# A mixture-of-experts stage: gate and up products in three one-pass terms with the tokens stationary, 32 blocks in fixed order, results scattered to token order

## The edit

- `project_output`: slot entries become pairs (token row; row in a result plane, that is the token, plus 1048 for its second expert). The first 32 blocks are the first 128-slot row of experts 0 to 31, in that order; only blocks beyond a first one go through the search. The weights of blocks 0 and 1 are asked for without waiting for the router. SP loads the 32 fixed rows of the table directly, POOL gathers up to 16 more; POOL gathers x for blocks 0 and 1. `dest` is gone.
- `experts`: gate and up stand side by side in one 512-wide moving operand, cut in `w_hi` (ScalarE, a copy to fp32r) and `w_lo` (VectorE, a subtraction), 8 pieces per block, each held once; x is cut likewise and stationary. 24 one-pass products of 512 columns replace the 64 instructions. The hidden rows come out with tokens on partitions, so 2 more transposes and a copy follow. The product with w_down of block b-1 is done in body b. Bodies: an even number, at least 32.
- Result rows leave through POOL's indirect DMA with bounds check, straight to `planes` in token order; empty slots move nothing (one lane of empty slots goes to a spare row).
- `combine`: 9 plain loads by SP, all asked for at the start into 9 buffers; stores of the outputs follow on the same queue.
- `project_input`: the 33 clearing stores are gone.

```diff
@@ project_input @@
-                with pool.Fori(2 * ROWS // P, BLOCKS) as b:
-                    pool.dma_start(d["expert_out"][bass.ds(b * P, P), :].rearrange("p (x n) -> p x n", n=P),
-                                   zero[:].unsqueeze(1).to_broadcast([P, D // P, P])).then_inc(zeroed, 16)
@@ project_output @@
-                sp.wait_ge(experts_found, 1)
-                load_expert(k, sp, 0, 0)
-                sp.wait_ge(first_asked, 1)
-                load_down(k, sp, 0, 0)
-                load_expert(k, sp, 1, 1)
-                load_down(k, sp, 1, 1)
+                for e in range(2):
+                    load_expert(k, sp, e, e)
+                for e in range(2):
+                    load_down(k, sp, e, e)
+                sp.wait_ge(scattered, 16 * 2 * NT)
+                sp.dma_start(slots[0][:], d["slot_token"].rearrange("(e q) o -> e (q o)", e=EXPERTS)[:, 0:2 * P]).then_inc(slots_loaded, 16)
...
-                link(V.tensor_scalar(k.turns[:], incl[0:1, EXPERTS - 1:EXPERTS], -4.0, None, ALU.add))
+                link(V.tensor_scalar(k.turns[:], incl[0:1, EXPERTS - 1:EXPERTS], float(EXPERTS - 3), None, ALU.add))
@@ experts: SP @@
+                    if ahead > 1:
...
+                        sp.wait_ge(lo_made, b * KD + KD)
+                        sp.sem_inc(load_due, 1)
+                        sp.dma_start(raw[:, i, 0, :], wg_d[bass.ds(e, 1)]...).then_inc(w_loaded[i], 16)
+                        sp.dma_start(raw[:, i, 1, :], wu_d[bass.ds(e, 1)]...).then_inc(w_loaded[i], 16)
+                    if ahead and after(b, 1):
...
+                        sp.wait_ge(y_done, b)
+                        sp.dma_start(wd[:, 1 - i, :], wd_d[bass.ds(e, 1)]...).then_inc(d_loaded[1 - i], 16)
@@ experts: POOL @@
+                def store(b, i):
...
+                    pool.wait_ge(y_kept, b + 1)
+                    pool.sem_inc(store_due, 1)
+                    nc.gpsimd.indirect_dma_start(out=d["planes"], out_offset=bass.IndirectOffsetOnAxis(ap=to[i][:, 0:1], axis=0),
+                                                 in_=y[i][:], in_offset=None, bounds_check=2 * ROWS, oob_is_err=False).then_inc(stored[i], 16)
+                def body(b, i, ahead):
+                    if ahead > 1:
+                        gather(b + 2, i)
+                    if after(b, 1):
+                        store(b - 1, 1 - i)
@@ experts: TensorE @@
+                def gate_up(b):
+                    pe.wait_ge(x_lo, b + 1)
+                    if after(b, 1):
+                        pe.wait_ge(h_done, b)
+                    pe.sem_inc(turn_due, 1)
+                    for c in range(KD):
+                        pe.wait_ge(lo_made, b * KD + c + 1)
+                        pe.sem_inc(turn_due, 1)
+                        nc.tensor.matmul(gu[:], xT_hi[:, c, :], w_hi[:, c, :], start=(c == 0), stop=False)
+                        nc.tensor.matmul(gu[:], xT_lo[:, c, :], w_hi[:, c, :], start=False, stop=False)
+                        nc.tensor.matmul(gu[:], xT_hi[:, c, :], w_lo[:, c, :], start=False, stop=(c == KD - 1)).then_inc(used, 1)
+                def body(b, i, ahead):
+                    gate_up(b)
+                    if ahead:
+                        turn_x(b + 1, 1 - i)
+                    if after(b, 1):
+                        down(b - 1, 1 - i)
+                    turn_h(b)
@@ experts: ScalarE @@
+                def keep_hi(b, i):
+                    act.wait_ge(w_loaded[i], (b - i) * 16 + 32)
+                    for c in range(KD):
+                        if after(b, 1):
+                            act.wait_ge(used, b * KD + c + 1 - KD)
+                        nc.scalar.copy(w_hi[:, c, :].rearrange("p (j f) -> p j f", j=2), raw[:, i, :, c * DE:(c + 1) * DE]).then_inc(hi_made, 1)
                 def body(b, i, ahead):
                     if ahead:
+                        keep_hi(b + 1, 1 - i)
+                    act.wait_ge(used, b * KD + KD)
+                    nc.scalar.activation(act_g[:], gu[:, 0:DE], ACT.Silu).then_inc(silu_done, 1)
                     if ahead:
+                        keep_x(b + 1)
+                    if after(b, 1):
+                        keep_y(b - 1, 1 - i)
@@ experts: VectorE @@
                 def body(b, i, ahead):
+                    if ahead:
+                        make_lo(b + 1, 1 - i)       # 8 subtractions, each behind hi_made
                     dve.wait_ge(silu_done, b + 1)
...
+                    nc.vector.tensor_tensor(h[:], act_g[:], gu[:, DE:], ALU.mult).then_inc(h_done, 1)
                     if ahead:
+                        make_x_lo(b + 1)            # one subtraction, 128x1024
+                    dve.wait_ge(h_turned, b + 1)
...
+                    nc.vector.tensor_copy(hT[:].rearrange("p c t -> p (c t)"), hps[:, 0:DE]).then_inc(h_kept, 1)
@@ combine @@
+                for t, (r0, n) in enumerate(TILES):
+                    sp.dma_start(y[t][0:n], d["planes"][0:2 * ROWS].rearrange("(j r) n -> r j n", j=2)[r0:r0 + n]).then_inc(loaded[t], 16)
+                    if t == 0:
+                        sp.dma_start(nf[:], d["norm_final"].partition_broadcast(P)).then_inc(nf_loaded, 16)
```

More of the change, by code:

```diff
@@ L2618, in turns @@
+        hi_made, lo_made, used = (s.sem(f"ex_{n}") for n in ("hi_made", "lo_made", "used"))
+        x_turned, x_hi, x_lo, silu_done, h_done, h_turned, h_kept, y_done, y_kept = (
+            s.sem(f"ex_{n}") for n in ("x_turned", "x_hi", "x_lo", "silu_done", "h_done", "h_turned", "h_kept", "y_done", "y_kept"))
+        LEAST, MOST = (EXPERTS - 4) // 2, (BLOCKS - 4) // 2
         def turns(eng, body):
-            more = eng.value_load(k.turns[0:1, 0:1], min_val=(2 * ROWS // P - 4) // 2, max_val=TURNS)
+            more = eng.value_load(k.turns[0:1, 0:1], min_val=LEAST, max_val=MOST)
@@ L2635, in fixed, with after @@
             return isinstance(b, int)
+        def after(b, n):
+            return not fixed(b) or b >= n
         with nc.Block() as block:
@@ new lines, in body @@
+                def body(b, i, ahead):
[3 more added lines that the diff above has]
+                        store(b - 1, 1 - i)
+                more = turns(pool, body)
+                store(more * 2 + 3, 1)
+                pool.wait_ge(stored[0], more * 16 + 32)
+                pool.sem_inc(store_due, 1)
+                pool.wait_ge(stored[1], more * 16 + 32)
+                pool.sem_inc(store_due, 1)
+            @block.tensor
@@ L2733, in _ @@
-            @block.scalar
-            def _(act):
-                def body(b, i, ahead):
-                    act.wait_ge(gu_done, b + 1)
-                    if not fixed(b) or b >= 2:
-                        act.wait_ge(h_done, b - 1)
-                    nc.scalar.activation(act_g[:, i, :], gu[:, i, 0, :], ACT.Silu).then_inc(silu_done, 1)
-                    if ahead:
-                        keep_x(act, nc.scalar.copy, 0, x_kept_a, b + 1, 1 - i)
-                    keep_y(act, nc.scalar.copy, 0, y_kept_a, b, i)
-                keep_x(act, nc.scalar.copy, 0, x_kept_a, 0, 0)
-                turns(act, body)
+                        keep_hi(b + 1, 1 - i)
@@ L2747, in _, with make_lo @@
+                    act.wait_ge(used, b * KD + KD)
+                    nc.scalar.activation(act_g[:], gu[:, 0:DE], ACT.Silu).then_inc(silu_done, 1)
+                    if ahead:
+                        keep_x(b + 1)
+                    if after(b, 1):
+                        keep_y(b - 1, 1 - i)
+                keep_hi(0, 0)
+                keep_x(0)
+                more = turns(act, body)
+                keep_y(more * 2 + 3, 1)
             @block.vector
             def _(dve):
+                def make_lo(b, i):
+                    for c in range(KD):
+                        dve.wait_ge(hi_made, b * KD + c + 1)
+                        nc.vector.tensor_tensor(w_lo[:, c, :].rearrange("p (j f) -> p j f", j=2), raw[:, i, :, c * DE:(c + 1) * DE],
+                                                w_hi[:, c, :].bitcast(F32).rearrange("p (j f) -> p j f", j=2), ALU.subtract).then_inc(lo_made, 1)
```

302 lines of the change are left out of this document (142 added, 160 removed).

## What the kernel has to compute

```
xb = h[tok]                                              # 128 x 1024, empty slots unused
y  = (silu(xb @ w_gate[e]) * (xb @ w_up[e])) @ w_down[e] # 1024->256, 1024->256, 256->1024
out[tok] += y * slot_weight
y_prompt, y_sample = rms_norm(x + out, norm_final)
```

## Baseline

| what | value |
| --- | --- |
| median of three timed executions | 2638.27 us |
| profiled execution, span from first to last instruction | 2634.8 us |
| TensorE matmul busy | 2423.4 us, 92% |
| VectorE, ScalarE, POOL busy | 44%, 33%, 25% |
| last stages | `project_output` to about 2161 us, `experts` to about 2586 us, `combine` to the end |
| moved over the span | 390.22 MB |

### Its profile

One profiled execution on the slowest core, in us unless ns is written; L12 is line 12 of the kernel. 1 busy time (PEld: TensorE's weight loads), 2 busy tenths in 40 slices (PEclk: granted clock), 3 DMA queues, 4 the chain that ended last, 5 costly groups with the idle time before them and its releaser, 6 DMA issues. The chain is left out here.

```text
span 2634.8 us, 48106 instructions
## 1 busy us (share of the span) xinstructions
PE 2423.4 (92%) x19566; PEld 1899.0 (72%) x19566; DVE 1170.0 (44%) x2273; ACT 857.8 (33%) x1783; POOL 659.4 (25%) x705
## 2 busy tenths in 40 slices
PE   6999999999799999699999998899989959999991
PEld 5999999999688888445666665666653538888871
DVE  6375664332257776335555555444442441111115
ACT  5157741141123232225455554344421111111112
POOL 0220000011145555133333331444420120010103
PEclk9999999999789999799999999899999969999996
DMA  4572233334344533310000000767636038999876
GB/s 144 167 241 72 89 104 105 112 127 142 104 131 114 150 96 95 113 45 25 26 25 26 25 25 20 274 238 279 242 120 226 33 119 287 320 329 319 320 278 218
DMA packets 184202, 390.22 MB, mean 148 GB/s; under 512 B 35489, under 2 KB 127045, under 8 KB 163118
## 3 DMA queue, kind: packets, MB, share of 16 engines
q1 hardware_dynamic: 148509, 236.82, 27.3%
q0 software_dynamic: 35504, 150.71, 15.7%
HBM read 306.54 MB, written 89.85 MB: 150 GB/s over the span
## 5 line engine op out<-in xcount | busy, mean ns | idle before, releaser
L136 PE MATMUL pi_acc<-hT_hi,pi_w_hi 128*128 128x352 f32 (+1 forms) x1152 | 378.3, 328 | 0.0
L136 PE MATMUL pi_acc<-hT_lo,pi_w_hi 128*128 128x352 f32 (+1 forms) x1152 | 371.3, 322 | 0.0
L136 PE MATMUL pi_acc<-hT_hi,pi_w_lo 128*128 128x352 f32 (+1 forms) x1152 | 371.3, 322 | 0.0
L136 PEld LDWEIGHTS pi_acc<-hT_hi,pi_w_hi 128*128 128x128 f32 x1152 | 217.2, 189 | 4.0 <-issue 3.8
L136 PEld LDWEIGHTS pi_acc<-hT_lo,pi_w_hi 128*128 128x128 f32 x1152 | 217.0, 188 | 4.0 <-issue 3.8
L136 PEld LDWEIGHTS pi_acc<-hT_hi,pi_w_lo 128*128 128x128 f32 x1152 | 216.9, 188 | 0.0
L1657 PE MATMUL at_sc<-at_keyT,at_qT 96*128 96x512 f32 (+5 forms) x480 | 161.1, 443 | 3.2 <-POOL at_qT L1587 2.3
L1913 ACT ACTIVATE at_p<-at_sc,at_nm 16x16 f32<-16x16 f32 (+5 forms) x144 | 100.7, 699 | 155.4 <-DVE at_nm L1776 154.3
L2704 PEld LDWEIGHTS ex_gu<-ex_xT,wg 128*128 128x128 f32 x1056 | 132.8, 201 | 19.7 <-issue 19.7
L1774 DVE TENSOR_REDUCE at_mx<-at_sc 16x1 f32<-16x16 f32 (+5 forms) x144 | 101.3, 704 | 95.8 <-PE at_sc L1661 94.8
L2429 PE MATMUL po_acc<-po_w,po_mix 128*128 128x512 f32 (+1 forms) x288 | 128.5, 600 | 10.3 <-DMA po_w<-w_out 10.3
(11 more groups left out here) (498 smaller groups left out, 4624.2 us busy)
## 6 DMA issues: line engine op xcount, KB each, us to landing
wg<-w_gate SPq DMA_DIRECT2D x33, 1024.0 KB, 6.0
wu<-w_up SPq DMA_DIRECT2D x33, 1024.0 KB, 8.2
wd<-w_down SPq DMA_DIRECT2D x33, 1024.0 KB, 8.6
pi_piece<-w_in SPq DMA_DIRECT2D x64, 384.0 KB, 3.4
expert_out<-pi_zero POOLq DMA_DIRECT2D x33, 512.0 KB, 12.0
expert_out<-ex_y SPq DMA_DIRECT2D x33, 512.0 KB, 8.6
projT<-pi_xr POOLq DMA_DIRECT2D x24, 524.0 KB, 3.2
convT<-pi_yn POOLq DMA_DIRECT2D x24, 512.0 KB, 2.9
```

Of the source, the lines that this page charges most:

```text
L136: last = nc.tensor.matmul(out, lhs[a], rhs[b], start=(start and i == 0), stop=(stop and i == 2))
```

## Measured

Faster: a run takes 1.6% less time than it did.

Median of four runs 2595.39 us (2591.6 to 2596.39), the kernel before beside it 2639.01 us (2634.27 to 2640.8): ratio 0.984, 95% interval 0.9824 to 0.9856. The forecast was 2571 us in a range of 2550 to 2608. The sign came out, and so did TensorE's price of a block; the size did not: the span fell by 45.0 us (2634.8 to 2589.8), and 67.7 were forecast. The time lies inside the stated range but outside the forecast's own 2560 to 2585.

What follows compares the result with a forecast made beforehand. TensorE sets the pace with DMA close behind; first gate_up at 2169.4, body 0 8.7, 31 x 10.5, loop exit 4.6 and the tail reach 2518.9, 67.7 us gained: 2571 us, range 2550 to 2608.

Steps and rivals of the forecast that it cites:

- TensorE's price: Block in experts: 24 products 5.45 us, transposes 1.0, w_down 3.54, two more transposes 0.25; sum 10.24 us against 12.16.
- The period: Block in experts: 3.69 MB at 354 GB/s give 10.4 us, plus 0.1 for two close resources: 10.5 us.
- Slack is some 0.9 us: ScalarE and VectorE chain behind the products: rest of x ready at 9.3 us, next gate_up wants it at 10.24.
- rival A: Loop of experts: DMA bound at 320 GB/s, period 11.5 us, 32 x 1.0 us more, time 2603; chance 0.20.
- rival B: Loop of experts: POOL and VectorE in each other's way, period grows by 0.8 us, time 2597; chance 0.08.
- E: Inner loop of gate_up: increments behind `lo_made` waits run TensorE's array empty, 8 x 0.50 us, time 2689; chance 0.06.
- D: Loop of experts: 34 bodies instead of 32 if a second block were used, time 2592; chance 0.02.
- The head: Start of experts: transposes 6 us sooner, longer chain behind them; 1.8 us stay, first gate_up at about 2169.4.
- Body 0: First body, without w_down: 5.45 + 1.0 + 0.25, plus 2.0 for half clock, 8.7 us.
- The tail: After the last turn: copy 0.8, w_down 3.54, copy 1.2, scatter issue 1.1, landing about 3, next stage 1.0.
- Combine: Combine stage: up to 4.5 us saved by plain loads, up to 4 lost to a late first store; taken as 0.
- Clearing stores: project_input: 17 MB less stored gains nothing, since TensorE's work covers them; uncovered, worth a few us at most.

Runs made afterwards that it cites:

- direct: The changed kernel with result rows stored by plain DMA from POOL's queue in block order, instead of scattered rows: 2594.85 us, period 10.72.

## Looking back

### Why the prediction was right in kind and short in size

**TensorE's price: right, 0.2 us too high.** The scaling from 384 to 512 columns (0.227 forecast, 0.228 to 0.23 measured) holds, with 5.56 us for the 24 products in place of 5.45. Transposes at 0.88, w_down at 3.44 and the hidden rows' transposes at 0.15 when nothing interrupts are each some 0.1 us below the forecast's terms, so a block is 10.03 instead of 10.24 (no w_down loads).

**The period: the mechanism right, the term for the loads mis-sized.** The sum had 10.4 and 0.1 for two resources this close; it became 10.73, because I priced DMA by bytes over a rate. The rate was never the plain limit: 369 GB/s ran at the same period, and the other order of requests reached 10.25. What was missing is the time at which a load is asked for: the raw weights of block b+2 stand in SP's queue behind the wait for w_down's buffer, 3.0 us after their own is free, and behind w_down's bytes; they land with `w_up` last, at 12.0 us, and ScalarE's next copies need it. The "Slack is some 0.9 us" of the chain was too small for that. The sign named for rival A (ScalarE waiting for loads at the start of its 8 copies, TensorE idle at gate_up) is what one sees, at 343 GB/s in 2200 to 2500 us where A had 320, and with A's cost only in part: 0.23 us a block above the forecast where A had 1.0. The measured time is nearest to rival B's 2597, whose mechanism isn't seen; that is coincidence. The Trainium skill (HBM Reference, Specifications (TRN2)) says that a core streaming alone measures well above its 358 GB/s share. The 411 of the earlier trace rows and the 422 that combine's loads reach here from 2550 to 2568 us agree; with `direct` at 369, 358 is no ceiling for this kernel.

**E refuted:** the three products behind each wait follow one another at 0.23 us, and TensorE is busy 260.00 of 260 us in the kernel without w_down loads. **B not seen:** a subtraction lasts 0.685 us in the median (0.676 to 0.778), near the 0.674 of the 1.08 ns slope, but they follow one another at 0.61 to 0.62 us, so that eight take 4.94 us and not 5.4. At 2168.87, ahead of POOL's first work in the loop at 2170.52, they take 4.90. The rule of the Trainium skill on contention (GPSIMD Engine Reference, Key points) has no price here that these rows show. **D:** 32 bodies ran.

**The head: half right.** From the router's last pair of scatters to the transposes 16.8 us instead of 21.05, so 4.2 of the some 6 us came. The rest did not lie in the weights' 6 MB: in 2160 to 2170 the DMA share is 0.16 now, and all engines still start 5.8 us after POOL's last gather issue ends at 2162.44. The chain behind it, 6.9 forecast, is 6.8. Body 0 is the term that I mis-sized. The +2.0 for one cold gate_up was near: it takes 7.86 us against 5.57 later. But TensorE then idles 2.07 and 1.38 us in steps of the chain, so that body 1's gate_up begins at the lower level too. By the forecast's own chain the rest of x is ready 9.3 us after a warm gate_up begins, hence 11.3 us here, and without w_down's product nothing covers that; the sum took 8.7. Of the 1.5 us left to the measured 12.83, 1.28 are a table load of ScalarE between its last copy and silu (2183.90). In the kernel before, that load ran beside the first gate products (2171.16), long ahead of the first silu (2180.94).

**The tail: mis-sized by 5.5 us.** Behind the start of the scatter's issue I had 5.1 us: issue, 3 us of landing and 1.0 to the next stage; it is 9.2. The landing is no longer than that (the scatter's traffic ends near 2535, 1.7 us after its issue), but the next stage begins 8.2 us after the end of POOL's issue. No row of the kernel before shows a stage that ends with a store of POOL's, and the 1.0 had none behind it. The other 1.5 us lie ahead of the scatter: the last w_down product begins 1.50 us after the transposes (0.8 in the sum), behind a result copy, and POOL issues 0.85 us after the last copy's end.

**Combine: right** in total (48.35, forecast 48.2) and in kind: the stall behind the store of y_sample is 3.13 us (up to 4), and it ends 13.4 us after the store's issue at 2553.52. In the kernel with POOL's stores this store lands 4.6 us after its issue and the stall is gone, so it was this queue. That the total came out to 0.2 us has luck in it: the second profile of the kernel before has 49.5 us where the first has 48.2.

**Clearing stores: the step "Nothing" is not safe.** The projections showed no loss or gain, as argued. But the ten profiles of changed kernels without these stores, some of them with the edits above, have project_output at 1984.0 to 1994.7 against 1979.2 to 1981.5 in three with them, one of 1986.3 speaking against. I had looked for a cost beside the stores and not 500 us behind them. The "few us at most" for uncovered stores had no working either: 17 MB at the 338 GB/s of the earlier trace rows are some 50 us of the DMA engines. The cause of this 3.6 us stays open.

### What to carry to other kernels

When a kernel comes within a few per cent of two resources, price a load by when its buffer comes free, by its place in the queue and by who needs it first, and not by bytes over GB/s alone: here the order of two requests was worth 0.5 us of a 10.7 us block. To see which resource sets a period, take away one load at a time: two thirds of the gate and up products gone left the period at 10.6 us, w_down's loads gone brought 10.03. A body that runs without the work which covers a chain elsewhere (the first one, here) has to be priced by the chain. And compare stage starts, not only the stage that was changed: here 3.6 us of the difference to the forecast lay in stages that no edit but the clearing stores touches.

### What was not expected of the hardware

- The `experts` stage of the changed kernels ended 8.2 to 8.5 us after the end of POOL's last DMA issue, plain or indirect, though the data of its last stores landed in about 3; before, with the last store by SP, combine began 3.6 us after the start of SP's issue. At the start of the loop it is 5.8 us behind a gather of POOL.
- Gathered and scattered rows (0.27 MB of each per block, one queue) moved no slower than plain loads: 14.97 MB in 12.9% of 300 us is 387 GB/s while busy, the loads' 88.01 MB in 77.9% are 377.
- The granted clock after an idle time differs between kernels with the same TensorE work there: in 725 to 800 us 0.84 to 0.86 in the four profiles with the clearing stores, 0.77 to 0.82 in the ten without. Whether stores so far ahead (they fill the DMA engines at 120 to 135 us) cause this, and how, stays open.
